# Splitting a GpSimd subtraction of 1024 columns into four of 256

## The diff under test

GpSimd's subtraction of one page, one instruction over 1024 columns, becomes four instructions over 256 columns each. The semaphore that tells TensorE and the page loads of the finished low half is raised by the last of the four.

```diff
+LO_PARTS = 4
@@ block.gpsimd
         def low(n):
             slot = (SPLIT0 + n) % SLOTS
             pool.wait_ge(S("hi_ready"), n + 1)
-            nc.gpsimd.tensor_tensor(w_lo[:, slot, :], ring[:, slot, :], w_hi[:, slot, :].bitcast(F32), ALU.subtract)\
-                .then_inc(S("lo_ready"), 1)
+            for part in range(LO_PARTS):
+                r = slice(part * PAGE // LO_PARTS, (part + 1) * PAGE // LO_PARTS)
+                last = nc.gpsimd.tensor_tensor(w_lo[:, slot, r], ring[:, slot, r], w_hi[:, slot, r].bitcast(F32), ALU.subtract)
+            last.then_inc(S("lo_ready"), 1)
```

## What the kernel has to compute

```python
x = x + merged @ w_out                       # "out", after "branch"
h = rms_norm(x, norm2_g) @ w_up              # "up": 1024 x 5632
acc = conv_b + sum(hp[:, i:i + t] * conv_w[i] for i in range(3))
gate, val = split(acc, 2)
x = x + (silu(gate) * val) @ w_down          # "down": 2816 x 1024
...
proj = rmsnorm(h, norm1_g_2) @ w_in_2        # "in2", "tok2"
h = h + concat([attn, rec]) @ w_out_2        # "out2"
qp = rmsnorm(h, norm2_g_2) @ peer_wq_2       # "wq"
h = h + peer(...)                            # 16 of 16384 experts per token and head
```

## Baseline

| | |
|---|---|
| median of three runs | 1756.93 us (1756.18 to 1756.93) |
| profiled execution, time | 1760.58 us |
| profiled execution, span of the trace | 1759.0 us |
| granted TensorE clock, mean | 0.893 of full speed |
| TensorE matmuls busy | 1397.6 us (79%) |
| VectorE busy | 1081.6 us (61%) |
| GpSimd busy | 656.6 us (37%) |
| ScalarE busy | 474.2 us (27%) |

### Profiler output for the unedited kernel

How to read it: one execution, slowest core, us unless ns; L and a number is a source line. 1 busy time by engine, 2 the same in 40 slices (tenths; PEclk the granted TensorE clock), 3 DMA queues, 4 the chain that set the end, 5 groups by cost and what they waited for, 6 DMA issues and landing times.

```text
span 1759.0 us, 19545 instructions
## 1 busy us (share of the span) xinstructions
PE 1397.6 (79%) x6992; PEld 1015.5 (58%) x6992; DVE 1081.6 (61%) x2134; ACT 474.2 (27%) x900; POOL 656.6 (37%) x398
## 2 busy tenths in 40 slices
PE   6969959969769999999564897777777777777785
PEld 6859749748669999999343893222232223232222
DVE  2133976142535786332785656777777777777764
ACT  1011312133425665444321432111111111111111
POOL 0000000000365888878000664444444445454540
PEclk9989969779999999999766999888888888888898
DMA  5534300013243666655000458999999999999993
GB/s 196 156 96 123 117 1 1 1 36 108 89 151 100 189 183 188 189 169 163 32 1 28 140 204 324 392 395 393 399 399 399 394 387 385 389 396 392 387 419 139
DMA packets 67056, 380.36 MB, mean 216 GB/s; under 512 B 7456, under 2 KB 7584, under 8 KB 33696
## 3 DMA queue, kind: packets, MB, share of 16 engines
q0 software_dynamic: 36864, 268.45, 37.7%
q1 hardware_dynamic: 29232, 106.97, 19.8%
q10 hardware_dynamic: 880, 3.89, 0.6%
HBM read 378.23 MB, written 1.05 MB: 216 GB/s over the span
## 4 chain that ended last, share of the span: by engine, by line
PE 54%; DVE 20%; DMA 12%; POOL 5%; issue 5%; ACT 3%; DVEq 0%; ACTq 0%; SPq 0%; POOLq 0%
PE bank L368 24%; DMA arena_block<-in_experts,arena_block 12%; PE bank L707 9%; POOL arena_block L1524 5%; PE bank L384 4%; PE bank L396 2%; DVE arena_mix L1077 2%; PE bank L407 1%; PE bank L500 1%; PE bank L508 1%; PE bank L506 1%; PE bank L637 1%; PE bank L654 1%; PE bank L598 1%; PE bank L366 1%
## 5 line engine op out<-in xcount | busy, mean ns | idle before, releaser
L707 PE MATMUL bank<-arena_block 128*128 128x512 f32 x1024 | 499.8, 638 | 175.3 <-DVE arena_block L1485 174.7
L1512 POOL TENSOR_TENSOR w_lo<-ring,w_hi 128x1024 fp32r<-128x1024 f32 x138 | 336.0, 2450 | 705.4 <-ACT w_hi L760 705.3
L707 PEld LDWEIGHTS bank<-arena_block 128*128 128x128 f32 x1024 | 197.7, 202 | 476.7 <-DVE arena_block L1485 275.9
L1524 POOL DMA_INDIRECT arena_block<-in_experts,arena_block x256 | 320.4, 1252 | 351.7 <-PE bank L707 308.0
L1482 DVE SCALAR_TENSOR_TENSOR arena_block<-arena_block 128x1024 f32<-128x1024 f32 x256 | 312.9, 1222 | 40.8 <-DMA arena_block<-in_experts,arena_block 37.0
L1015 ACT ACTIVATE arena_block<-arena_block 128x1 f32<-128x1 f32 x256 | 51.9, 203 | 484.5 <-DVE arena_block L1482 484.5
L368 PE MATMUL bank<-x_hi,w_hi 128*128 128x256 f32 x640 | 182.3, 285 | 0.0
L760 ACT ACTIVATE w_hi<-ring 128x1024 fp32r<-128x1024 f32 x138 | 145.0, 1054 | 136.0 <-PE bank L368 54.3
L368 PE MATMUL bank<-x_lo,w_hi 128*128 128x256 f32 x640 | 181.1, 283 | 0.0
L368 PE MATMUL bank<-x_hi,w_lo 128*128 128x256 f32 x640 | 181.1, 283 | 0.0
L1485 DVE TENSOR_SCALAR arena_block<-const,arena_block 128x128 f32<-128x128 f32 x256 | 106.4, 416 | 99.4 <-ACT arena_block L1015 99.4
(11 more groups left out here) (355 smaller groups left out, 2166.1 us busy)
## 6 DMA issues: line engine op xcount, KB each, us to landing
ring<-in_pages SPq DMA_DIRECT2D x200, 512.0 KB, 3.6
arena_block<-in_experts,arena_block POOLq DMA_INDIRECT x256, 12.0
const<-in_const ACTq DMA_DIRECT2D x1, 1096.0 KB, 9.3
x_res<-in_xT SPq DMA_DIRECT2D x2, 512.0 KB, 6.9
arena_mix<-in_memT ACTq DMA_DIRECT2D x1, 1024.0 KB, 13.1
arena_block<-in_subkT ACTq DMA_DIRECT2D x1, 1024.0 KB, 4.9
out_T<-h_norm SPq DMA_DIRECT2D x1, 1024.0 KB, 3.9
arena_mix<-in_gate_g ACTq DMA_DIRECT2D x1, 256.0 KB, 15.7
```

The lines of the kernel that those rows point to most:

```text
L707: last = mm(y[j][:, :], diag[:, slot, :], uv[slot][:, D + j * 512:D + (j + 1) * 512], start=start, stop=stop)
L1512: nc.gpsimd.tensor_tensor(w_lo[:, slot, :], ring[:, slot, :], w_hi[:, slot, :].bitcast(F32), ALU.subtract)\
L1524: nc.gpsimd.indirect_dma_start(out=uv[slot], out_offset=None, in_=A["experts"], in_offset=bass.IndirectOffsetOnAxis(ap=eidx[:, tt, m:m + 1 ...
```

## Measured

The kernel now needs 0.98% more time.

The changed kernel took 1775.25 us (median of six runs, 1768.24 to 1781.02) against 1756.93 us (1755.94 to 1761.13): a ratio of 1.0098, 95% interval 1.007 to 1.0126: 18.3 us between the medians, 17 us by the ratio. Its runs lie much further apart than those of before. The profiled execution took 1774.71 us (before: 1760.58 us); its spans, 1772.6 against 1759.0 us, differ by 13.6 us.

A forecast was written before the change was run, and what follows sets the result against it. TensorE was taken to bound the kernel where the change acts. Held-up starts 1.2 us, VectorE between parts 2 us, less 2 us at the gain multiplications, plus some 2 us for GpSimd falling behind: 1760 us, range 1754 to 1773 us.

The forecast's parts named there:

- A start costs 0.13 us: On GpSimd, each of three added instruction starts a page costs 0.13 us, from traced memsets of 99 to 119 ns.
- 4497 ns for 2048 columns: The skill's GpSimd figure, set against 2450 ns for 1024 columns: a start of 0.4 us, time about 1800 us.
- GpSimd stays just under TensorE's 2.88 us a page: In the up and down pages, GpSimd needs 2.85 us a page, so the long stretch should not move.
- the 0.4 of 0.43 us of spare time: Added starts take 0.4 us a page of the 0.43 us by which TensorE's page outlasts GpSimd's.
- VectorE's other waits for GpSimd lie beside busy matmuls: Outside the gain multiplications, VectorE's waits for GpSimd were taken to run beside busy matmuls; no term in the sum.
- Held-up starts cost 3.2 us: Before the branch products and at the second block's head, TensorE waits: 1.2 us for starts, 2 us for VectorE.
- VectorE between the parts: Where TensorE waits for a low half, VectorE could run between GpSimd's parts and delay it, an estimated 2 us.
- The gain multiplications give 2 us back: At eight gain multiplications, 9.42 us on the chain with 5.6 us waiting, shorter waits make 7 to 8 us.
- The strongest way to the other side: With 0.2 us a start, GpSimd paces TensorE over 65 pages: 1766 us; no separate chance, slower overall 0.42.

## Review

### Why the prediction was wrong

The forecast was 1760 us, no change beyond 0.2%, in a range of 1754 to 1773 us; the changed kernel took 1775.25 us. **The main cause of the loss is that GpSimd, cut into four parts a page, no longer pauses, and that single VectorE instructions are then held out of SBUF for 6 to 15 us until GpSimd runs dry.** In the trace two such instructions, which make low halves of activations in the down stage, took 14.74 and 6.37 us where they take 0.48 us alone, and the down stage with its norm sum took 77.42 us in place of 69.92, 7.5 of the 13.6 us between the two traces. Behind the first, ScalarE waited for VectorE, GpSimd for ScalarE and TensorE for GpSimd, which cost 1.9 us; at the second, at the end of the stage, TensorE waited for the low halves of the activations themselves, and with a lower granted clock after it (0.86 in place of 1.00) this cost 5.6 us. With only the eight instructions of this kind in the down stage fed from PSUM, and GpSimd's work unchanged, the stage took 69.92 us again.

Point by point:

- *A start costs 0.13 us, taken from one-column memsets.* Right: 0.143 us. The Trainium skill's 4497 ns for 2048 columns (GPSIMD Engine Reference, 3.1 Elementwise — side-by-side cycle accounting) had been set against a mean of 2450 ns and had given an estimated 0.4 us and 1800 us; that mean held waits for VectorE, the 2.36 us at which undisturbed pages followed each other would have given an estimated 0.2 us, and no run shows a start of 0.4 us.
- *GpSimd stays just under TensorE's 2.88 us a page, so the up stage does not move.* Right in its result only (123.83 us before and after): quiet pages take 2.79 us, those that VectorE cuts into 2.98 us, some 2.89 us on average, so GpSimd was no longer faster than TensorE and lived on its lead. The low half of a page was ready 1.6 to 2.9 us ahead of its first matmul before the change, about one page and not three; after it 0.8 us ahead early in up and 0.2 to 0.3 us at its end (start of that matmul less the end of the low half, in the two traces). What the prediction failed to see in its own sum is that the 0.4 of 0.43 us of spare time which it spent was GpSimd's pause.
- *VectorE's other waits for GpSimd lie beside busy matmuls.* This is the step that failed. It took for granted that waits become shorter when the instruction waited for does. Most did (VectorE's busy time fell by 31 us in out and up), but three were longer than any before: 14.74, 6.37 and 6.30 us. The two in the down stage did not stay beside busy matmuls: they held ScalarE up, which stopped GpSimd, and TensorE waited 1.5 us for GpSimd and 3.8 us for VectorE. For the third, in the second block's head (the first two pages of its "tok2" projection), no other engine was seen to wait.
- *Held-up starts cost 3.2 us, at the first low half and the second block's head.* Mis-sized: 6.3 us. The first low half cost 2.3 us more, the wait before the head's first matmul 1.2 us and the head itself 2.8 us: its two pages took 7.52 us in place of 4.75, part of it VectorE between the parts, as the prediction had expected.
- *The gain multiplications give 2 us back.* Right: 9.42 us became 6.80 us, 2.6 us.
- *The strongest way to the other side is that GpSimd paces TensorE by 0.17 us a page.* A real mechanism, but not what lengthened this kernel's up or down stage: with a pause added before every page GpSimd did become the pace and the out and up stretch grew from 156 to 163 us; without it the stretch was 155.9 us. Two parts of 512 columns, which still leave pauses, took 1760.36 us, a ratio of 1.0011 (0.9999 to 1.0024).

The Trainium skill (SBUF — State Buffer, Who interferes with whom) says that a VectorE instruction with two SBUF inputs, or in a mode that uses two ports, contends with GpSimd; that issue order decides who blocks; and, of the two-port modes, that whoever issues first gets the shared ports for the whole instruction. The traces agree on which instructions wait: with one of its two inputs in PSUM the same instruction took 0.48 us under the same GpSimd load. On who gets in they differ: the instruction of 14.74 us was recorded as started during one GpSimd part, 0.48 us before the next, and still let twenty more go by. The measurement decides.

Open: which instruction is held out. In the changed kernel's trace some seventy VectorE instructions that met GpSimd's parts took over 0.1 us longer than alone, and all but three got in within 0.7 us; the moment within a part at which they came does not separate them (0.18 us after a part's start for one that stuck, 0.17 and 0.18 us for two others of the same kind that did not). With the subtraction cut in two parts there were also stretches of 13 parts without a pause and no instruction over 1.3 us among the low halves. So a missing pause was found wherever an instruction stuck, and a pause of 0.143 us a page removed the stalls, but it is not all that it takes. Nor is the rest of the loss fully shared out: with a pause of GpSimd before each page from the down stage on, and no instruction held out there, 10.8 us stay between the medians. That trace shows 2.3 us at the first low half, 3.3 us of pace in down, 2.3 us before the second block's head and 3.5 us in it, with 2.6 us back at the gain multiplications; so part of the loss is GpSimd's longer page and not the stalls. The expert loads, whose code the change does not touch, took 691 to 697 us in the seven traces, so a difference of a few microseconds between two traces need not be the change. The 2.5 us of the attention stage go with a lower granted clock (0.67 against 0.69) and were 0.2 us in a second trace of the changed kernel, so they are not put down to the change.

### What to carry to other kernels

Before an instruction is cut up so that another engine waits less for it, look at the pauses of the engine that runs it: if the added starts fill them, a neighbour that contends with it for SBUF may wait not for one part but until the engine runs dry. Watch the longest instruction of the neighbour, not the mean, and follow who waits behind it: a stall of 14.7 us cost 1.9 us where nothing needed its result soon, and one of 6.4 us cost 5.6 us where TensorE did. A deliberate pause of 0.14 us a page kept the neighbour moving here, at a cost of 7 us where the engine had no time to spare; an operand in PSUM did so for the instruction that had it. Of the kernels with several parts, the one with two, which left the engine pauses, cost least.

### What was not expected of the hardware

- A VectorE instruction of 0.48 us was held out for 14.7 us by GpSimd instructions of 0.74 us each that follow one another without a gap, in both traces of the changed kernel, and ended 0.28 us after the last of them.
- It need not have two tensors as input: a 128x4 multiply and add with constants was held for 6.30 us, and one of 128x512 from SBUF for 12.72 us.
- GpSimd instructions of one queue overlap by some 0.04 us in the records; a wait for the engine's own last page turns that into a gap of 0.143 us.
